# Key products on VectorE instead of GpSimd, and sample attention in two groups of four sequences

### What is the reference?

```python
def diff_weights(s, lam):
    p = jax.nn.softmax(s, axis=-1)
    return p[:, :, 0] - lam * p[:, :, 1]
...
    s_past = jnp.einsum('bqhcd,bkhcd->bhcqk', q, k_past).astype(jnp.float32) * scale
    s_new = jnp.einsum('bqhcd,bkhcd->bhcqk', q, k_new).astype(jnp.float32) * scale
...
    a = diff_weights(jnp.concatenate([s_past, s_new], axis=-1), lam).astype(v_new.dtype)
    return (jnp.einsum('bhqk,bkhe->bqhe', a[..., :P], v_past)
            + jnp.einsum('bhqk,bkhe->bqhe', a[..., P:], v_new))
```

### What does the change do?

- The product of a key page with its query is issued by VectorE (`page_products`), no longer by GpSimd, which keeps only the loads of the queries. The reduction of a page stands one chunk behind its product.
- The 64 products are spread over x = 9 to 108: two for every three chunks up to the fiftieth page, then one about every 1.9 chunks.
- The softmax is done in two halves, for sequences 0 to 3 at x = 57 and for sequences 4 to 7 at x = 110. The values of the first four pass in eight steps at x = 68 to 120, during the keys of the others; those of the others at x = 123 to 146.
- Key and value pages share the ring in one order, sorted by when they are needed.
- Prompt heads and the steps of the convolution get other chunk numbers; `q_bcast` and the softmax's small tiles get other places, and with them four waits ahead of the gates' outputs.

The core of the diff:

```diff
-        K_SUM = [8 + 27 * j // 25 for j in range(B * PAGES)]
-        K_LOAD = [j - 2 * K_CH // 2 if j < PAGE_SLOTS else K_SUM[j] - 4 for j in range(B * PAGES)]
-        SOFTMAX = K_SUM[-1] + 1
-        NEW_TOKEN = SOFTMAX + 10
-        V_STEP = [SOFTMAX + 11 + 4 * s for s in range(2 * PAGES)]
-        V_LOAD = [K_SUM[B * PAGES - PAGE_SLOTS + v] + 5 if v < PAGE_SLOTS else V_STEP[v // SEQS] + v % SEQS - 1
-                  for v in range(B * PAGES)]
+        PAGES_K, STEP_PAGES = B * PAGES, SEQS
+        K_MULT = [9 + 3 * j // 2 if j < 50 else 84 + 19 * (j - 50) // 10 for j in range(PAGES_K)]
+        SOFTMAX = [K_MULT[PAGES_K // 2 - 1] + 2, K_MULT[-1] + 2]
+        SOFTMAX_BANKS = (7, 6), (4, 5)
+        V_STEP = [68 + 15 * s // 2 if s < PAGES else 123 + 17 * (s - PAGES) // 5 for s in range(GROUPS * PAGES)]
         BY_HEAD = V_STEP[PAGES - 1] + 5, V_STEP[-1] + 3
         BY_HEAD_BANK = 5, 6
-        HEAD = 40, 52, 64, 90, 100, 117, 127, 137
+        HEAD = 38, 50, 62, 77, 87, 122, 131, 140
         TURN, VALUES = 6, 8
         NORMED = (0, 1, 2), (3, 4), (5, 6, 7)
         NORM = [HEAD[heads[-1]] + VALUES + 5 for heads in NORMED]
+
+
+
+        PAGE_ORDER = sorted([(K_MULT[j] - 3, "k", j) for j in range(PAGES_K)]
+                            + [(V_STEP[v // SEQS] + 1 - (SEQS - 1 - v % SEQS), "v", v) for v in range(PAGES_K)])
+        PAGE_INDEX = {(kind, n): i for i, (_, kind, n) in enumerate(PAGE_ORDER)}
+        PAGE_LOAD = []
+        for i, (need, kind, n) in enumerate(PAGE_ORDER):
+            freed = -2 * K_CH
+            if i >= PAGE_SLOTS:
+                _, was, m = PAGE_ORDER[i - PAGE_SLOTS]
+                freed = K_MULT[m] + 5 if was == "k" else V_STEP[m // SEQS] + 9
+            PAGE_LOAD.append(max(freed, min(i - 8, need + 1) if i < PAGE_SLOTS else need + 1,
+                                 PAGE_LOAD[-1] if PAGE_LOAD else -8))
+            assert PAGE_LOAD[-1] <= need + 4, (i, need, kind, n, PAGE_LOAD[-1])
...
             for b in range(SEQS):
                 query(b)
-            for j in range(B * PAGES):
-                b, slot = j // PAGES, j % PAGE_SLOTS
-                if j % PAGES == 0:
-                    if b >= 1 and b + SEQS - 1 < B:
-                        pool.wait_ge(k_mult, PAGES * b)
-                        query(b + SEQS - 1)
-                    pool.wait_ge(qb_landed[b % SEQS], 16 * (b // SEQS + 1))
-                pool.wait_ge(kv_landed[slot], 16 * (j // PAGE_SLOTS + 1))
-                keys = kv_ring[:, slot]
-                nc.gpsimd.tensor_tensor(keys, keys, q_bcast[:, b % SEQS], ALU.mult).then_inc(k_mult, 1)
+            for b in range(SEQS, B):
+                pool.wait_ge(k_mult, PAGES * (b - SEQS + 1))
+                query(b)
...
+                for g in range(GROUPS):
+                    turn, sums = SOFTMAX_BANKS[g]
+                    if x == SOFTMAX[g] - 1:
+                        pe.wait_ge(ss_max1, g + 1)
+                        if g == 1:
+                            pe.wait_ge(o_turned, 2)
+                        nc.tensor.transpose(ps[0:64, turn, 0:P], s_max[:], ident[:]).then_inc(ss_turned, 1)
+                    if x == SOFTMAX[g] + 1:
+                        pe.wait_ge(ss_diag, g + 1)
+                        nc.tensor.matmul(ps[:, turn, 0:64], ones[0:64], s_diag[:], start=True, stop=True).then_inc(ss_bcast, 1)
+                    if x == SOFTMAX[g] + 7:
+                        pe.wait_ge(ss_sums, g + 1)
+                        nc.tensor.matmul(ps[:, sums, 0:64], ones[:], s_max[:], start=True, stop=True).then_inc(ss_den, 1)
+                    if x == SOFTMAX[g] + 10:
+                        pe.wait_ge(ss_attn, g + 1)
+                        nc.tensor.matmul(ps[:, sums, 0:SEQS * HEADS], ones[:], s_attn(g)[:, :, PAGES], start=True, stop=True
+                                         ).then_inc(new_bcast, 1)
                 for step in range(2 * PAGES):
                     if x == V_STEP[step]:
+                        if step == 0:
+                            pe.wait_ge(o_new_ready, 1)
                         if step == PAGES:
+                            pe.wait_ge(ss_attn, 2)
                             pe.wait_ge(sums_ready, 1)
                         page_values(step)
...
                 if name == "conv_gate":
-                    if i == 0:
-                        sc.wait_ge(ss_shift, 1)
-                    if i == 2:
-                        sc.wait_ge(ss_attn, 1)
+                    sc.wait_ge(k_mult, PAGES * (SEQS + i + 1))
                     take_out(0, K_CH, ACT.Sigmoid, lambda m: sig_conv[:, MC * i + m])
...
+            def page_products(j):
+
+                slot = PAGE_INDEX["k", j] % PAGE_SLOTS
+                b = j // PAGES
+                if j % PAGES == 0:
+                    v.wait_ge(qb_landed[b % SEQS], 16 * (b // SEQS + 1))
+                v.wait_ge(kv_landed[slot], 16 * (PAGE_INDEX["k", j] // PAGE_SLOTS + 1))
+                keys = kv_ring[:, slot]
+                V.tensor_tensor(keys, keys, q_bcast[:, b % SEQS], ALU.mult).then_inc(k_mult, 1)
+
             def page_scores(j):

-                keys = kv_ring[:, j % PAGE_SLOTS]
+                keys = kv_ring[:, PAGE_INDEX["k", j] % PAGE_SLOTS]
                 v.wait_ge(k_mult, j + 1)
                 V.tensor_reduce(scores[:, j // PAGES, j % PAGES], keys.rearrange("p (g d) -> p g d", d=HD),
                                 AX, ALU.add).then_inc(k_free, 1)
...
+            def softmax(x, g):
+
+                first = SOFTMAX[g]
+                turn, sums = SOFTMAX_BANKS[g]
+                mine = scores[:, SEQS * g:SEQS * (g + 1)]
+                by_score = mine.rearrange("p b s c -> p b c s")
+                by_seq = s_max[:].rearrange("p (b c) -> p b c", b=SEQS)
+                if x == first:
                     v.wait_ge(new_scored, 1)
...
+                    v.wait_ge(k_free, PAGES_K // 2 * (g + 1))
+                    V.tensor_reduce(by_seq, by_score, AX, ALU.max).then_inc(ss_max1, 1)
...
+                    V.tensor_tensor(s_attn(g), e[:, :, :, :, 0], rec[:, :, :, :, 0].broadcast_to([P, SEQS, SLOTS, HEADS]), ALU.mult)
+                    then(V.tensor_tensor(e[:, :, :, :, 1], e[:, :, :, :, 1],
+                                         rec[:, :, :, :, 1].broadcast_to([P, SEQS, SLOTS, HEADS]), ALU.mult))
+                    V.tensor_tensor(s_attn(g), s_attn(g), e[:, :, :, :, 1], ALU.add).then_inc(ss_attn, 1)
...
-                    if x == CONV + 6 + half:
+                    if x == CONV + 5 + 2 * half:
...
-                    if x == CONV + 14 + half:
+                    if x == CONV + 17 + half:
...
-                for j in range(B * PAGES):
-                    if x == K_SUM[j]:
+                for j in range(PAGES_K):
+                    if x == K_MULT[j] + 1:
                         page_scores(j)
+                for j in range(PAGES_K):
+                    if x == K_MULT[j]:
+                        page_products(j)
+                if x == V_TURN + 7:
+                    v.wait_ge(tok_ready, 8)
+                    v.wait_ge(v_new_ready, 1)
+                    V.memset(s_flat[:], 0.0)
                 for h in head_at(x, 4):
                     prompt_max(h)
                 for h in head_at(x, 7):
@@ -1506,7 +1535,8 @@
                 for i in range(len(NORMED)):
                     if x == NORM[i] + 2:
                         head_norm(i)
-                softmax(x)
+                for g in range(GROUPS):
+                    softmax(x, g)
```

More of the change, by code:

```diff
@@ L52 @@
 SEQS = 4
+GROUPS = B // SEQS
 HEAD_STATS = 22
@@ L189, in program @@
         attn_t = at("attn_t", [P, 3, P], F32, zv_at + 4608)
-        s_flat = at("s_flat", [P, B * SLOTS * HEADS + 32], F32, zv_at + 6144)
-        s_attn = s_flat[:, 0:B * SLOTS * HEADS].rearrange("p (b s h) -> p b s h", b=B, s=SLOTS)
-        top = max(top, zv_at + 6144 + (B * SLOTS * HEADS + 32) * 4)
+        s_flat = at("s_flat", [P, GROUPS, SEQS * SLOTS * HEADS + P // SEQS], F32, zv_at + 6144)
+        top = max(top, zv_at + 6144 + GROUPS * (SEQS * SLOTS * HEADS + P // SEQS) * 4)
         g_at = (top + 31) // 32 * 32
         sig_conv = at("sig_conv", [P, DT, N])
[L196 to L202, removed]
+        q_bcast = at("q_bcast", [P, SEQS, DC], F32, g_at + DT * TILE - SEQS * DC * 4)
         c_at = (top + 31) // 32 * 32
@@ L224, in program, with s_attn @@
         o_tok = at("o_tok", [P, 3, PT, VD], F32, ln_at + 1792)
+        s_max = at("s_max", [P, SEQS * 2 * HEADS], F32, ln_at + 4864)
+        s_rec = at("s_rec", [P, SEQS * 2 * HEADS], F32, ln_at + 5120)
+        s_diag = at("s_diag", [SEQS * 2 * HEADS, SEQS * 2 * HEADS], F32, ln_at + 5376)
+        s_col = at("s_col", [SEQS * 2 * HEADS, 1], F32, ln_at + 5632)
+        def s_attn(g):
+            return s_flat[:, g, 0:SEQS * SLOTS * HEADS].rearrange("p (b s h) -> p b s h", b=SEQS, s=SLOTS)
         ps = ctx.enter_context(nc.psum_tensor("ps", [P, 8, 512], F32))
@@ L406, in page @@
```

(105 more changed lines are left out.)

### Where does the old version spend its time?

How to read it: one execution, slowest core, us unless ns; L and a number is a source line. 1 busy time by engine, 2 the same in 40 slices (tenths; PEclk the granted TensorE clock), 3 DMA queues, 4 the chain that set the end, 5 groups by cost and what they waited for, 6 DMA issues and landing times.

```text
span 2350.7 us, 45699 instructions
## 1 busy us (share of the span) xinstructions
PE 2287.9 (97%) x18625; PEld 2253.0 (96%) x18625; DVE 1354.5 (58%) x1381; ACT 995.1 (42%) x1204; POOL 206.0 (9%) x101
## 2 busy tenths in 40 slices
PE   8999999999999997989999999999999999999997
PEld 8999999999999896989988899989999999999997
DVE  4544444454555769999744446685444454445554
ACT  4444444443333453344454454444444444434333
POOL 1000000000000047875000000000000000000001
PEclk9999999999999998999999999999999999999998
DMA  6555555555555676978788854545555555555553
GB/s 228 192 174 185 171 187 170 188 174 186 179 180 180 207 257 240 346 276 311 213 299 282 283 182 165 194 145 187 171 187 170 189 176 186 170 189 179 180 180 109
DMA packets 231579, 474.13 MB, mean 202 GB/s; under 512 B 17856, under 2 KB 19968, under 8 KB 231456
## 3 DMA queue, kind: packets, MB, share of 16 engines
q1 hardware_dynamic: 226304, 465.76, 59.5%
q0 software_dynamic: 1472, 4.38, 0.5%
q10 hardware_dynamic: 3680, 2.24, 0.4%
HBM read 467.88 MB, written 4.43 MB: 201 GB/s over the span
## 4 chain that ended last, share of the span: by engine, by line
PE 87%; DVE 10%; DMA 1%; issue 1%; ACT 1%; POOL 0%; ACTq 0%; SPq 0%; DVEq 0%
PE ps L512 29%; PE ps L513 28%; PE ps L514 28%; DVE w_lo L1094 5%; DVE scores L1294 3%; PE ps L704 1%; DVE rope_t L1308 1%; DMA w_raw<-in_w_in 0%; ACT y_norm L898 0%; PE ps L608 0%; ACT w_hi L810 0%; DMA q_bcast<-q_scratch 0%; DVE attn L1353 0%; DMA w_raw<-in_ffn_w_gate 0%; DVE stats L1341 0%
## 5 line engine op out<-in xcount | busy, mean ns | idle before, releaser
L1094 DVE TENSOR_TENSOR w_lo<-w_raw,w_hi 128x1024 fp32r<-128x1024 f32 x752 | 971.9, 1299 | 890.4 <-ACT w_hi L810 888.3
L810 ACT ACTIVATE w_hi<-w_raw 128x1024 fp32r<-128x1024 f32 x752 | 792.2, 1059 | 1084.4 <-PE ps L514 1031.3
L512 PE MATMUL ps<-x_hi,w_hi 128*128 128x264 f32 x4096 | 1174.3, 287 | 22.8 <-issue 10.4
L513 PE MATMUL ps<-x_lo,w_hi 128*128 128x264 f32 x4096 | 1169.5, 286 | 0.0
L514 PE MATMUL ps<-x_hi,w_lo 128*128 128x264 f32 x4096 | 1168.7, 285 | 0.0
L512 PEld LDWEIGHTS ps<-x_hi,w_hi 128*128 128x128 f32 x4096 | 777.7, 190 | 36.9 <-issue 29.7
L513 PEld LDWEIGHTS ps<-x_lo,w_hi 128*128 128x128 f32 x4096 | 776.2, 190 | 0.0
L514 PEld LDWEIGHTS ps<-x_hi,w_lo 128*128 128x128 f32 x4096 | 774.5, 189 | 0.0
L512 PE MATMUL ps<-h_hi,w_hi 128*128 128x264 f32 x1408 | 401.1, 285 | 0.0
L513 PE MATMUL ps<-h_lo,w_hi 128*128 128x264 f32 x1408 | 400.6, 285 | 0.0
L514 PE MATMUL ps<-h_hi,w_lo 128*128 128x264 f32 x1408 | 400.4, 284 | 0.0
(11 more groups left out here) (212 smaller groups left out, 1177.4 us busy)
## 6 DMA issues: line engine op xcount, KB each, us to landing
w_raw<-in_ffn_w_gate SPq DMA_DIRECT2D x176, 512.0 KB, 3.5
w_raw<-in_ffn_w_up SPq DMA_DIRECT2D x176, 512.0 KB, 4.1
w_raw<-in_ffn_w_down SPq DMA_DIRECT2D x176, 512.0 KB, 3.6
w_raw<-in_w_in SPq DMA_DIRECT2D x160, 512.0 KB, 4.5
kv_ring<-in_cache_k SPq DMA_DIRECT2D x64, 512.0 KB, 5.5
kv_ring<-in_cache_v SPq DMA_DIRECT2D x64, 512.0 KB, 5.6
w_raw<-in_w_o SPq DMA_DIRECT2D x32, 512.0 KB, 4.1
w_raw<-in_w_conv_out SPq DMA_DIRECT2D x16, 512.0 KB, 5.3
```

The costliest lines, as they stand in the source:

```text
L512: nc.tensor.matmul(acc, wh, hi[:, kt], start=(kt == 0), stop=False)
L513: nc.tensor.matmul(acc, wh, lo[:, kt], start=False, stop=False)
L810: nc.scalar.activation(w_hi[:, s], w_raw[:, s], ACT.Copy).then_inc(w_hi_ready, 1)
L1094: V.tensor_tensor(w_lo[:, s], w_raw[:, s], w_hi[:, s].bitcast(F32), ALU.subtract).then_inc(w_lo_ready, 1)
```

### How long did it take before?

| | before |
|---|---|
| median time, 3 runs | 2356.43 us (2354.94 to 2356.95) |
| profiled execution, its time | 2352.54 us |
| its span in the profile | 2350.7 us |
| TensorE busy in the span | 2287.9 us, 97% |
| VectorE busy | 1354.5 us, 58% |
| ScalarE busy | 995.1 us, 42% |
| GpSimd busy | 206.0 us, 9% |
| DMA | 474.13 MB, mean 202 GB/s |
| chain of waits that ended last | TensorE 87%, VectorE 10%, DMA 1%, issue 1%, ScalarE 1% |

### What did the forecast say?

TensorE was taken to set the end where not starved by VectorE. From 2356.4 us, less 32 us of loss, plus 12 us of remaining stalls, the forecast was 2336 us, range 2323 to 2353.

### Did it help?

The edit saved 1.5% of the run time.

The changed kernel takes 2320.88 us (median, 2320.55 to 2321.48), the kernel before 2355.68 us (2354.82 to 2356.95) beside it: a ratio of 0.9852, 95% interval 0.9835 to 0.9869, or 34.8 us less. One execution out of ten of the last kernel under Experiments took 3263 us at a granted clock of 0.64 over its whole length; it is left out of that kernel's median.

The account below looks back on a forecast made before the run.

Parts of the forecast that it names:

- the loss before the change: TensorE starved by VectorE during the key products: 28.4 us idle, 285 matmul records fewer in 240 us; taken as 32 us.
- the stalls left after it: TensorE stalls from local imbalance in the changed kernel, chunks 84 to 107 being densest; 12 us allowed.
- GpSimd's products hold VectorE up: During the key products, VectorE's split takes 1985 ns beside GpSimd's 2945 ns products, against 1.22 us once they are over.
- VectorE's work hardly falls: Over the key products, VectorE gets back 52 us and perhaps 12 more, but takes on 77 us of products and reductions.
- the whole gain must come from spreading: With VectorE's work hardly falling, the gain was to come from spreading it over chunks 9 to 111.
- 64 us of standstill given back: VectorE time freed from GpSimd's products: 67 splits at 0.77 us give 52 us, rope products perhaps 12 more.
- 77 us of products added: 64 key products added to VectorE, estimated at 1.2 us each: 77 us.
- count of missing matmul records: During the key products, 285 matmul records fewer than in the later stretch, worth about 35 us.
- a balance: Over chunks 9 to 111, VectorE needs 325 us and TensorE 319 us, so they nearly balance.
- The chunks with the convolution: Chunks 84 to 107 of the changed schedule, expected to be the densest; 12 us of stalls left for local imbalance.
- The feared case: VectorE, working in order, waits for key pages itself and those waits fall on TensorE: 2366 us; slower given 0.08.

Follow-up runs that it names:

- the last kernel under Experiments: Kernel before, with GpSimd made to wait ahead of page 16's product until VectorE has done the rope of the prompt's keys: 2349.93 us, ratio 0.9983.

### Why was the prediction right and wrong?

The change makes the kernel 34.8 us faster; the prediction had the direction and, in the main, the mechanism, but gave 20 us, and the measured 2320.88 us lies 2 us under its range. Two terms of its sum were mis-sized: the loss before the change, put at 32 us, was 39.5 us, and the stalls left after it, put at 12 us, were 6.4 us.

**The main cause.** While the key pages pass, VectorE must keep up with TensorE, and before it did not. Two things overloaded it: GpSimd's products made its instructions stand still for longer than the products cost VectorE itself, and the pages came too densely. Counted from the first to the last reduction of a key page, with the number of weight splits (one for each chunk) in that stretch:

| | us | splits | VectorE busy per split | TensorE waits around it | kernel |
|---|---|---|---|---|---|
| before | 246.3 | 68 | 3.60 us | 28.4 us | 2354.0 us |
| products moved, schedule dense | 237.5 | 69 | 3.42 us | 14.8 us | 2338.6 us |
| products on GpSimd, schedule spread | 339.0 | 100 | 3.20 us | 11.9 us | 2336.9 us |
| both, the change | 324.6 | 100 | 3.04 us | 2.4 us | 2320.9 us |
| GpSimd's products nearly left out | 211.4 | 68 | 2.49 us | none | 2314.5 us |

(VectorE's busy times there are 245.11, 235.84, 319.50, 304.07 and 169.07 us.) The windows of the third and the fourth kernel of the table, all engines, are:

```profile
865.10:1204.10 339.00, 327.03 (x2638) 313.04 (x2637) 319.50 (x275) 159.54 (x247) 175.34 (x66) 0.98 0.82 288
```

```profile
865.70:1190.30 324.60, 322.15 (x2632) 309.33 (x2631) 304.07 (x338) 159.64 (x247) 2.12 (x4) 0.99 0.87 302
```

TensorE's own pace is 3.11 us a chunk in the dense schedule, where it never waits, and 322.15 us busy for 100 chunks, 3.22 us each, in the spread one, where it also does value steps. At 3.60 us VectorE starved it; at 3.04 us it nearly never does. Spreading alone takes 17.0 us off, moving alone 15.4, together 34.8, and with the products nearly left out 39.5 us is all there was to gain. Taken the other way, moving the products within the spread schedule takes 16.1 us off (2336.9 to 2320.9), and spreading them once moved 17.7 (2338.6 to 2320.9). The intervals of the two halves are about 4 us to either side, so within them the change gains equally from both, and each half does nearly the same with or without the other.

**That GpSimd's products hold VectorE up** was right: the split fell from 1985 to 1217 ns. The Trainium skill's page "SBUF — State Buffer", section "Who interferes with whom", says that a VectorE instruction with two SBUF inputs contends with a GpSimd instruction that reads SBUF, and that the reduction does not; the trace agrees, as the reduction took 1208 ns beside GpSimd and 1210 ns without it.

**That VectorE's work hardly falls** was right as well: 1354.5 to 1347.9 us over the kernel, with a product at 1216 ns where 1.2 us was estimated. The conclusion that the whole gain must come from spreading was only half right. It rested on 64 us of standstill given back, counted from the splits and one rope product, against 77 us of products added. But 64 products take only about 72 us of VectorE's time (1.13 us each, see below), and about 80 us were given back (1354.5 us busy before, less 1346.3 - 72.3 without any product), since other instructions had stood still too. Moved alone, in the dense schedule, the products lower VectorE's work by 8.2 us (1354.5 to 1346.3), and in the spread schedule by 15.8 us (1363.7 to 1347.9); in an engine that sets the pace each such microsecond counts. Why moving alone gained 15.4 us by 8.2 us less work isn't fully accounted for. In the profiled executions the span is 13.0 us shorter and TensorE waits 13.6 us less. One long standstill went with the move: a rope product of 8 by 128, 0.27 us in itself, that had stood still for 12.12 us while GpSimd did five key products. With that standstill alone taken away, by a wait on GpSimd's side, the kernel took 2349.9 us, 4.1 us less.

**Two terms of the sum were mis-sized.** The loss was put at 32 us, from the idle time and the missing matmul records of a window of 240 us. It was 39.5 us: with GpSimd's products cut to one column the span is 38.3 us shorter than before, of which 28.4 are waits and 9.8 are busy time (2287.9 against 2278.1 us). The granted clock in the stretch was 0.94 before and 1.00 with the products cut, which goes with the longer busy time; but it isn't the whole account of it, since with the products moved in the dense schedule the clock was 0.97 and TensorE was busy 2288.5 us. The prediction's own count of missing matmul records gave 35 us for its window alone; it went below that.

The second term, 12 us left for stalls of imbalance, was 6.4 us (2320.9 less 2314.5): one wait of 2.4 us for the first group's softmax and 3.9 us of longer busy time; in the 40 us around the wait the matmuls came 34 short of 331. The 12 us were set aside beside a balance in which VectorE's instructions add up to 325 us against 319 us for TensorE, so with VectorE over the limit. The durations were nearly right: in the kernel after, the 338 instructions between the first and the last reduction last 328 us if added up, 53 of them for rope, heads, softmax and convolution, where the prediction put 47. But an instruction starts before the record of the one ahead of it ends (start, us, instruction):

```profile
925.97 1.20 DVE L1309 TENSOR_TENSOR kv_ring<-kv_ring,q_bcast 128x1024 f32<-128x1024 f32 x1
927.11 1.21 DVE L1105 TENSOR_TENSOR w_lo<-w_raw,w_hi 128x1024 fp32r<-128x1024 f32 x1
928.24 1.20 DVE L1315 TENSOR_REDUCE scores<-kv_ring 128x16 f32<-128x1024 f32 x1
929.37 1.20 DVE L1105 TENSOR_TENSOR w_lo<-w_raw,w_hi 128x1024 fp32r<-128x1024 f32 x1
```

They follow each other every 1.13 us, not every 1.2. So the 328 us take only 304.1 us of VectorE's time, and it had 20 us to spare in 324.6, where the prediction saw it 6 us over. TensorE in turn needed more than was put down for it: 29 us beside the weight products (322.15 less 2400 at 0.122 us) and not 20. The chunks with the convolution, feared as the densest, show no wait. The two errors, 7.5 and 5.6 us, point the same way and make 13 of the 15 us by which the forecast was too high; the rest is that the sum starts from 2356.4 us, while the 39.5 us are counted from 2354.0.

**The feared case did not come.** It was that VectorE, multiplying for itself, waits for late pages and holds TensorE up. VectorE never waits for a key page in the changed kernel, and the pages were not the limit: in the run with the one-column products they came at up to 372 GB/s without holding TensorE up.

### What carries over to other kernels?

Where several engines feed the one that sets the end, divide the busy time of each by the number of steps in the stretch, and compare it with the pace of the leader: what matters is who is above it there, not the share over the kernel. Take the busy time of a stretch for this, not the sum of the durations: here 304 us against 328. Before moving an operation from VectorE to GpSimd, or leaving it there, count what it costs VectorE in blocked time; here doing it itself was cheaper. When one striking wait is found, take away that wait alone before believing in it: here TensorE waited 17.0 us behind it, and the kernel became 4.1 us faster without it.

### What did the runs show of the hardware?

- A key product on GpSimd (two inputs from SBUF, 128 by 1024 float32, 2.31 us when undisturbed) costs VectorE more than doing it itself: moving 64 products to VectorE lowers its busy time by 8.2 us in the dense schedule and 15.8 us in the spread one, 0.13 and 0.25 us a product. VectorE's own product takes 1.13 us of its time where instructions follow each other, 72 us for 64, so GpSimd's costs it, as an estimate, 1.26 us (1354.5 less 1346.3 - 72.3, by 64) and 1.38 us (1363.7 less 1347.9 - 72.3, by 64). The kernel with the products cut to one column gives at least 1.19 us (1354.5 less 1278.4, by 64), with what the one-column products cost still in it. The Trainium skill's page "Perfetto Trace Analysis", section "Optimizing Scalar/DVE Operations", warns that moving work between these two might not help; here it cost.
- The blocking is mutual: between VectorE's splits four products of GpSimd took 13.38 us, 3.35 us each, and five took 11.55 us, 2.31 us each, while VectorE stood still. The difference, 1.04 us, is near the length of a split.
- A VectorE instruction can stand still for longer than one product of GpSimd: 12.12 us, over five of them in a row. The page "SBUF — State Buffer" of the Trainium skill, section "Summary: rules for kernel authors", has the second of two such instructions to issue block until the first has finished. Splits fit that (2.2 to 2.3 us instead of 1.2). This instruction does not: it waited for five, and by the record it had even started 0.43 us ahead of the first of them (910.61 against 911.04 us, where starts on GpSimd are rough). GpSimd was issuing the load of a query at that moment; that alone does not stop a rope product, since the same ones took 0.27 us beside such an issue when GpSimd's products were held back. Why it was passed over is not shown.
- Instructions with one input from SBUF can stand still too. A multiplication by a constant on 128 by 4 elements took up to 2.08 us beside a product of GpSimd in the kernel before, and 0.17 us each time in the kernel after (duration min/median/max in ns):

```profile
L1341 DVE TENSOR_SCALAR stats<-stats x8: 170/170/2083, 1001.4 to 1339.6; 128x4 f32<-128x4 f32 x8
```

```profile
L1362 DVE TENSOR_SCALAR stats<-stats x8: 170/170/172, 969.0 to 1316.9; 128x4 f32<-128x4 f32 x8
```

- The wait moves rather than vanishes: with the standstill of 12.12 us excluded by a wait on GpSimd's side, VectorE's busy time fell by only 1.0 us.
